# Last differential head scored by component, with the first output projection begun inside it

### What does this kernel compute?

```python
# differential attention, 8 heads, q/k in two components of 64, v of 128
sc = einsum('bqhcd,bkhcd->bhcqk', qb, k) * scale
p = softmax(sc, axis=-1)
p = p[:, :, 0] - lam * p[:, :, 1]
o = einsum('bhqk,bkhd->bqhd', p, v)
o = rmsnorm(o, subln_g) * (1.0 - lambda_init)
o = o.reshape(b, s, DA_WIDTH) * silu(z)
x = x + gate * (o @ w_out0)          # out0; then rmsnorm, and the latent (MLA) input projection
...
mod = (silu(c_2) @ w_ada_2 + b_ada_2)  # 6 x 1024 columns, made in "units" of 384 beside other work
```

### Which lines change?

The last head gets functions of its own. Scores, maxima, exponentials are done by component, each with its own two banks, and the combination of a query tile is done one query tile later. The load of the last quarter of the first modulation (`gate_b`) goes to another place, and its products start at query tile 3 instead of 1. Before the head's last gating, ScalarE and VectorE split the gated outputs of heads 0 to 6, and TensorE multiplies them (7 of the 8 slices of the sum) with the first two weight tiles of `out0`; the 8th slice follows. Unit 0's products are made before the last gating, from a buffer that comes free early. The other units come one weight tile later, and unit 6 moves behind the first two tiles of the latent input projection. Each load of a weight tile is issued before the load of a unit.

```diff
-    gate_b = view(h_at, NT, HALF)
+    gate_b = view(h_at + NT * S, NT, HALF)
...
-    mix_stage = [view(at, NT, MCH) for at in (sc_at + 2 * S, g_at, g_at + 5 * S)]
+    mix_stage = [view(at, NT, MCH) for at in (sc_at, g_at, g_at + 5 * S)]
...
             if self.units:
-                for sm, v in self.src_ready:
-                    wait(e, sm, v)
+                e.wait_ge(*self.first_unit_free)
                 mix_load(e, 0, MIX_A)
-                e.wait_ge(self.gl, self.bg + self.kt)
-                mix_load(e, 1, MIX_B)
+                for n in range(6):
+                    e.wait_ge(s["ws_low"], self.tile + n + 1)
+                    e.dma_start(self.raw(n % 2), self.w[:, :, (n + 2) * P:(n + 3) * P]).then_inc(self.full[n % 2], 16)
+                    if n == 1:
+                        e.wait_ge(self.gl, self.bg + self.kt)
+                        mix_load(e, 1, MIX_B)
+                    if n >= 2:
+                        e.wait_ge(s["md_acc"], MIX_M + n - 1)
+                        mix_load(e, n, (MIX_A, MIX_B)[n % 2])
+                mix_load(e, 6, MIX_C)
+                e.wait_ge(s["md_acc"], MIX_M + 6)
+                mix_load(e, 7, MIX_B)
+                return
             with e.Fori(0, 3) as it:
                 for j in range(2):
                     e.wait_ge(s["ws_low"], 2 * it + (self.tile + j + 1))
                     e.dma_start(self.raw(j), self.w[:, :, bass.ds(2 * P * it + (2 + j) * P, P)]).then_inc(self.full[j], 16)
-                    if self.units:
-                        e.wait_ge(s["md_acc"], 2 * it + (MIX_M + 1 + j))
-                        mix_load(e, 2 * it + (2 + j), (MIX_A, MIX_B)[j])
...
-            if self.b == 1:
+            if self.b < 2:
                 self.rest_pe(e)
+                self.unit_pe(e, 0)
...
-                    self.unit_pe(e, 2 * it + j)
+                    self.unit_pe(e, 2 * it + (j - 1))
             self.tile_pe(e, 6, 0)
-            self.unit_pe(e, 6)
+            self.unit_pe(e, 5)
...
-                mix_products(e, 0, MIX_A, 32)
-                with e.Fori(0, 3) as it:
-                    for j in range(2):
-                        self.tile_dve(e, 2 * it + j, j, True)
-                        mix_out(e, 2 * it + j)
-                        mix_products(e, 2 * it + (j + 1), (MIX_B, MIX_A)[j], 16 * it + (32 + 16 * j))
+                self.tile_dve(e, 0, 0, True)
+                with e.Fori(0, 2) as it:
+                    for i in range(2):
+                        self.tile_dve(e, 2 * it + (i + 1), 1 - i, True)
+                        mix_out(e, 2 * it + i)
+                        mix_products(e, 2 * it + (i + 1), (MIX_B, MIX_A)[i], 16 * it + (32 + 16 * i))
+                self.tile_dve(e, 5, 1, True)
+                mix_out(e, 4)
+                mix_products(e, 5, MIX_B, 64)
...
+        def pe_score(e, q, c):
+
+            if q == 0 and c == 0:
+                e.wait_ge(qkr, END + 1)
+                e.wait_ge(kcp, 2 * END + 2)
+            e.wait_ge(ex, part(q - 1, c) + 1 if q else 8 * END)
+            own = slice(64 * c, 64 * c + 64)
+            for n in range(2):
+                e.matmul(banks(2 * c + n), QHL[c][:, q * P:(q + 1) * P], KHH[c][:, n * HALF:(n + 1) * HALF],
+                         start=True, stop=False)
+            for n in range(2):
+                last = e.matmul(banks(2 * c + n), QHL[c][own, q * P:(q + 1) * P], KL[own, n * HALF:(n + 1) * HALF],
+                                start=False, stop=True)
+            last.then_inc(sc, 1)
+
+        def pe_last_head(e):
+            h, prev = END, END - 1
+            for q in range(8):
+                pe_score(e, q, 0)
+                if q >= 2:
+                    pe_trans(e, h, q - 2)
+                if q == 2:
+                    pe_v(e, h)
+                pe_score(e, q, 1)
+                if q == 0:
+                    pe_trans(e, prev, 7)
+                if q == 1:
+                    pe_pv(e, prev, 3)
+                if q == 2:
+                    pe_sumsq(e, prev, 1)
+                if q in (3, 5):
+                    pe_pv(e, h, (q - 3) // 2)
+                if q == 6:
+                    pe_sumsq(e, h, 0)
+            pe_pv(e, h, 2, False)
+            mod_pe(e, h + 3, PJ)
+            pe_trans(e, h, 6)
+            pe_trans(e, h, 7)
+            mod_pe(e, HEADS + 3, PJ, gate_b[:, 0, :], 4)
+            pe_pv(e, h, 3)
+            early_parts[0].early_pe(e, 0)
+            pe_sumsq(e, h, 1)
+            early_parts[0].early_pe(e, 1)
+
         def tensor(e):
             pe_first(e)
             pe_head(e, 0, None, 1)
             with e.Fori(1, HEADS - 1) as it:
                 pe_head(e, it, it - 1, it + 1)
-            pe_head(e, HEADS - 1, HEADS - 2, None)
-            pe_trans(e, HEADS - 1, 7)
-            mod_pe(e, HEADS + 3, PJ, gate_b[:, 0, :], 4)
-            pe_pv(e, HEADS - 1, 3)
-            pe_sumsq(e, HEADS - 1, 1)
+            pe_last_head(e)
...
+        def act_exp_part(e, q, c):
+            i = 2 * (q % 2) + c
+            e.wait_ge(mx, part(q, c) + 1)
+            e.activation(E1 if c else E0[q % 2], banks(2 * c, 2), ACT.Exp, bias=negmax[:, i:i + 1], scale=SCALE,
+                         accum_out=rowsum[:, i:i + 1]).then_inc(ex, 1)
+
+        def act_last_head(e):
+            h, prev, nxt = END, END - 1, early_parts[0]
+            for q in range(8):
+                act_exp_part(e, q, 0)
+                if q == 2:
+                    act_v(e, h)
+                act_exp_part(e, q, 1)
+                if q > 0:
+                    act_evac(e, h, q - 1)
+                else:
+                    act_evac(e, prev, 7)
+                if q == 1:
+                    act_o(e, prev, 1)
+                if q == 2:
+                    act_rstd(e, prev, 1)
+                if q in (3, 4):
+                    nxt.first_high(e, q - 3)
+                if q == 5:
+                    act_o(e, h, 0)
+                if q == 6:
+                    act_rstd(e, h, 0)
+            for k in range(3):
+                nxt.g_high(e, k)
+            act_evac(e, h, 7)
+            for k in range(3, 7):
+                nxt.g_high(e, k)
+            act_o(e, h, 1)
+            act_rstd(e, h, 1)
...
+        def dve_max_part(e, q, c):
+            i = 2 * (q % 2) + c
+            e.wait_ge(sc, part(q, c) + 1)
+            e.tensor_reduce(negmax[:, i:i + 1], banks(2 * c, 2), AX.X, ALU.max, negate=True)
+            e.drain()
+            e.tensor_scalar(negmax[:, i:i + 1], negmax[:, i:i + 1], SCALE, None, ALU.mult).then_inc(mx, 1)
+
+        def dve_probs_both(e, q):
+
+            i = 2 * (q % 2)
+            e.wait_ge(ex, part(q, 1) + 1)
+            e.reciprocal(rinv[:, 0:2], rowsum[:, i:i + 2])
+            e.drain()
+            e.tensor_tensor(rinv[:, 2:3], rinv[:, 1:2], neg_lam, ALU.mult)
+            e.tensor_scalar(E0[q % 2], E0[q % 2], rinv[:, 0:1], None, ALU.mult)
+            e.drain()
+            e.scalar_tensor_tensor(E0[q % 2], E1, rinv[:, 2:3], E0[q % 2], ALU.mult, ALU.add).then_inc(pr, 1)
+
+        def dve_last_head(e):
+            h, prev, nxt = END, END - 1, early_parts[0]
+            e.sem_inc(nxt.ev, 2)
+            for q in range(8):
+                dve_max_part(e, q, 0)
+                if q:
+                    dve_probs_both(e, q - 1)
+                if q == 2:
+                    dve_v(e, h)
+                dve_max_part(e, q, 1)
+                if q == 7:
+                    dve_gate(e, h, 0)
+                    dve_probs_both(e, 7)
+                if q > 0:
+                    dve_evac(e, h, q - 1)
+                else:
+                    dve_evac(e, prev, 7)
+                if q < 3:
+                    dve_mod(e, h, q)
+                if q == 3:
+                    dve_gate(e, prev, 1)
+                if 3 <= q <= 6:
+                    dve_last_gate(e, q - 2)
+            mod_out(e, h + 3, 24 + 3 * h, column["ada_b1"] + 3 * h, PJ)
+            nxt.first_low(e, 0)
+            dve_evac(e, h, 7)
+            mod_out(e, HEADS + 3, 20, column["ada_b0"] + 20, PJ, 4)
+            for k in range(7):
+                nxt.g_low(e, k)
+                if k == 3:
+                    nxt.first_low(e, 1)
+            mix_products(e, 0, MIX_A, 32)
+            dve_gate(e, h, 1)
...
+            mod_pe(e, MIX_M + 6, 4)
...
+            mix_products(e, 6, unit_at(6), 32 + 16 * unit_count(6))
...
-                if 2 <= i <= KP or KP + 2 <= i <= KP + 6:
+                if 1 <= i <= KP or KP + 2 <= i <= KP + 6:
...
-    out0 = OutProj("w_out0", 0, NT, 16, True, [], [(diff["pj"], 64)], [diff["gated"]], 16, H2, units=True)
+    early_out0 = []
+    diff = diff_attention(early_out0)
+    out0 = OutProj("w_out0", 0, NT, 16, True, [], [(diff["pj"], 64)], [diff["gated"]], 16, H2, 7, units=True)
+    out0.first_unit_free = diff["v_read"]
+    early_out0.append(out0)
```

More of the change, by code:

```diff
@@ L875, in vector @@
         def vector(self, e):
-            if self.b == 0:
-                e.sem_inc(self.ev, 2)
```

(25 more changed lines are left out.)

### Where does the old version spend its time?

How to read it: one execution, slowest core, us unless ns; L and a number is a source line. 1 busy time by engine, 2 the same in 40 slices (tenths; PEclk the granted TensorE clock), 3 DMA queues, 4 the chain that set the end, 5 groups by cost and what they waited for, 6 DMA issues and landing times.

```text
span 2971.6 us, 35330 instructions
## 1 busy us (share of the span) xinstructions
PE 2761.6 (93%) x13229; PEld 2193.1 (74%) x13229; DVE 1694.8 (57%) x2258; ACT 1330.9 (45%) x1906; POOL 0.2 (0%) x4
## 2 busy tenths in 40 slices
PE   6999999996899989999998899988799999999998
PEld 4777777774677767877876667666577878878787
DVE  7678888887676534444455635644764434434345
ACT  5666676663323234444443435655334323223233
POOL 0000000000000000000000000000000000000000
PEclk9999999997899989999999999999799999999999
DMA  7311111101445300000023210000211111111112
GB/s 257 103 35 50 44 34 49 49 28 56 163 135 176 118 16 10 16 6 9 13 93 116 64 29 22 24 13 15 99 36 50 44 48 48 46 48 41 51 39 85
DMA packets 218308, 176.76 MB, mean 59 GB/s; under 512 B 9610, under 2 KB 203106, under 8 KB 218210
## 3 DMA queue, kind: packets, MB, share of 16 engines
q1 hardware_dynamic: 216688, 171.07, 18.3%
q10 hardware_dynamic: 1522, 4.37, 0.4%
HBM read 158.12 MB, written 17.30 MB: 59 GB/s over the span
## 4 chain that ended last, share of the span: by engine, by line
PE 79%; DVE 8%; ACT 6%; DMA 2%; DVEq 2%; issue 2%; SPq 0%; ACTq 0%
PE PS L510 18%; PE PS L512 18%; PE PS L511 18%; PE PS L1295 4%; PE PS L1998 4%; PE PS L1268 2%; PE PS L1282 2%; PE PS L1272 1%; PE PS L1988 1%; PE PS L2489 1%; PE PS L2502 1%; PE PS L1959 1%; DMA gated<-in_w_ada 1%; PE PS L2513 1%; DVE rest L502 1%
## 5 line engine op out<-in xcount | busy, mean ns | idle before, releaser
L510 PE MATMUL PS<-h_high,w_high 128*128 128x512 f32 x2096 | 845.3, 403 | 46.7 <-DVE w_low L532 18.6
L511 PE MATMUL PS<-h_low,w_high 128*128 128x512 f32 x2096 | 825.5, 394 | 0.0
L512 PE MATMUL PS<-h_high,w_low 128*128 128x512 f32 x2096 | 825.0, 394 | 0.0
L510 PEld LDWEIGHTS PS<-h_high,w_high 128*128 128x128 f32 x2096 | 399.5, 191 | 148.1 <-issue 42.3
L512 PEld LDWEIGHTS PS<-h_high,w_low 128*128 128x128 f32 x2096 | 398.9, 190 | 86.1
L511 PEld LDWEIGHTS PS<-h_low,w_high 128*128 128x128 f32 x2096 | 399.9, 191 | 79.8 <-issue 1.3
L532 DVE TENSOR_TENSOR w_low<-raw_weights,w_high 128x1024 fp32r<-128x1024 f32 (+2 forms) x156 | 179.5, 1154 | 159.5 <-ACT w_high L527 158.5
L527 ACT ACTIVATE w_high<-raw_weights 128x1024 fp32r<-128x1024 f32 (+2 forms) x156 | 155.9, 1000 | 234.0 <-PE PS L512 231.7
L1372 ACT ACTIVATE residual<-PS,rest 128x1024 f32<-128x1024 f32 x128 | 141.5, 1111 | 179.0 <-DVE rest L1502 179.0
L3045 DVE SCALAR_TENSOR_TENSOR gated<-rest,gated 128x1024 f32<-128x1024 f32 x44 | 56.5, 1285 | 254.2 <-ACT gated L3013 254.2
L849 DVE SCALAR_TENSOR_TENSOR residual<-PS,rest,residual 128x512 f32 (+1 forms) x104 | 76.4, 749 | 155.6 <-PE PS L512 151.6
(11 more groups left out here) (359 smaller groups left out, 4168.9 us busy)
## 6 DMA issues: line engine op xcount, KB each, us to landing
raw_weights<-in_w_in SPq DMA_DIRECT2D x59, 512.0 KB, 4.1
raw_weights<-in_w_up SPq DMA_DIRECT2D x44, 512.0 KB, 3.9
gated<-in_w_ada SPq DMA_DIRECT2D x12, 1536.0 KB, 7.1
raw_weights<-in_w_out SPq DMA_DIRECT2D x24, 512.0 KB, 3.8
residual<-x_kept SPq DMA_DIRECT2D x3, 4096.0 KB, 14.0
rest<-in_ada_w SPq DMA_DIRECT2D x16, 576.0 KB, 4.9
activations<-in_ada_w SPq DMA_DIRECT2D x8, 1024.0 KB, 14.0
x_kept<-residual SPq DMA_DIRECT2D x2, 4096.0 KB, 13.2
```

The lines of the kernel that those rows point to most:

```text
L510: e.matmul(out_, wh[:, k, :], xh[:, k, cols], start=first, stop=False)
L511: e.matmul(out_, wh[:, k, :], xl[:, k, cols], start=False, stop=False)
L512: return e.matmul(out_, wl[:, k, :], xh[:, k, cols], start=False, stop=last_k)
```

### How fast was the old version?

| what | value |
|---|---|
| median of 3 runs | 2973.35 us |
| profiled execution, its span | 2973.39 us, 2971.6 us |
| TensorE busy over the span | 2761.6 us (93%) |
| VectorE, ScalarE busy over the span | 1694.8 us (57%), 1330.9 us (45%) |
| last head, first scores to last combination of probabilities | 680.98 to 763.1 us |
| TensorE busy in 692 to 718, 718 to 732, 732 to 745, 745 to 765 us | 13.47, 8.75, 9.40, 14.18 us |
| granted clock in these four | 0.70, 0.87, 0.78, 0.83 |
| TensorE busy, granted clock in 765 to 780 us | 6.86 us, 0.73 |
| first matmul of the third weight tile of `out0` | 806.58 us |
| TensorE busy, granted clock in 841 to 865 us (`out0`) | 24.00 us, 1.00 |

### What happened to the run time?

Change in run time: -0.23%.

The kernel takes 2966.73 us (median of 18 runs, 2960.52 to 2972.07); the kernel before takes 2973.41 us (18 runs). The ratio is 0.9977, 95% interval 0.997 to 0.9984: 6.7 us less, where 15 were forecast. The profiled execution has a span of 2965.5 us after 2971.6, so 6.1 us less.

A forecast was written before the change was run, and what follows sets the result against it. It took the change to act where TensorE isn't the limit: the last head and the step to the output projection. 14 + 6 - 4.5 = 15.5 us gained, so 2958 us, 8 times in 10 between 2947 and 2967.

The forecast's parts named there:

- The head: Last head: scores, maximum, exponential by component overlap the combination, gate load gets more time; 82 us become 68, 14 us gained.
- 62 us of VectorE's work: Last head: VectorE's own work that stays, maxima, combination, copy and modulation per query tile, with the gatings about 62 us.
- 6 us of stalls: Last head: 6 us added for stalls behind the value products.
- The step to the output projection: Last combination to third weight tile of the output projection: 43.5 us become about 38, 6 us gained.
- 31, 3 and 3 us: Same step: value product, 84 early and 12 left matmuls 31 us; lower clock 3; TensorE standing for third tile's split 3.
- Moving units and loads there gives nothing: Rest of the output projection: it is full of TensorE work, so moving units and loads there gives nothing.
- Unit 6 in the latent input projection: Unit 6's products, 0.4 + 4.8 us of VectorE, stand before the third latent weight tile's split: 4 to 5 us lost.
- The 2.5 us: Latent input projection, kernel before: TensorE already waited 2.5 us at the split of the third latent weight tile.

### Why was the prediction right in direction and wrong in size?

**The main cause.** The change gained 21.8 us up to the third weight tile of the first output projection and gave 14.6 us back behind it; with 1.1 us in code that it doesn't touch, 6.1 us less remained in the profiled executions, 6.7 us in the medians. The largest part given back, 6.7 us, is one load in the wrong place. The modulation of the second block is made in units, each from a load of 1.5 MB. Unit 7's load waits for unit 5's products, which the change makes one weight tile later, and it stands in the queue ahead of the first two weight tiles of the latent input projection. VectorE waited 5.6 us for those, ahead of taking out the last tile that the norm needs. With only these loads exchanged the stretch from the last weight tile of the output projection to the first matmul on normalized data went from 21.86 to 15.20 us, and the kernel took 2960.3 us (ratio 0.995, 0.9937 to 0.9963) instead of 2966.7 (0.997 to 0.9984).

**What the early matmuls were worth in all.** With the head's change alone, the early matmuls left out and the units where they were, the kernel took 2959.3 us, 7.4 us less than with the whole change. In that run's trace the step to the third weight tile takes 10.8 us more, and the four stretches behind it 16.3 us less. With the load of unit 7 put right the whole change took 2960.3 us, so even then no gain from the early matmuls, with the units that they move, is shown.

**The head: right in sum.** Forecast were 14 us, from the scores, maximum and exponential of one component running beside the combination, and from the later use of the gate's weights. The head went from 82.1 to 68.3 us, 13.9 less. With the head's change alone it took 68.2 us, and the kernel 2959.3 us (ratio 0.9954, 0.9941 to 0.9967). That the sum is right to 0.1 us is in part luck: the forecast had 62 us of VectorE's work and 6 us of stalls, and the trace has 57.8 us of busy VectorE and 10.5 us in which it isn't busy, 6.2 of them behind TensorE's transposes. TensorE's wait behind the exponentials fell by 7.0 us and the one behind the gate's weights by 9.3 us; no run separates what the order by component gave from what the load gave.

**The step to the output projection: right, a little low.** Forecast were 6 us, with 3 us of TensorE standing for the split of the third weight tile. Measured were 7.9 us (43.3 to 35.4 us) with a wait of 2.4 us. The forecast's terms, 31, 3 and 3 us, add up to 37 us and not to its 38; in the trace TensorE was busy for 32.0 us, where 34 were counted.

**"Moving units and loads there gives nothing": this step failed.** The forecast took from TensorE's full stretch in the output projection that neither later units nor another order of loads mattered, and didn't follow them to the end of the stretch. So it put their price at nothing, and the runs showed 2.8 and 6.7 us. Inside the stretch the cost was 2.8 us: 0.9 us of idle TensorE (60.60 busy of 61.47 us) and a granted clock of 0.97 where it was 1.00. At its end it was the 6.7 us above. Slack of 12 us between unit 7's load and the last weight tile (852.85 and 865.14 us) had shrunk to 1 us (846.14 and 847.12 us), since the tile began 18.0 us earlier and the load went out only 6.7 us earlier. No row of the profile before shows such a load as a wait.

**Unit 6 in the latent input projection: right in place and about in size.** Forecast were 4 to 5 us, from 5.2 us of products on VectorE ahead of the split of the third weight tile, for which TensorE was said to wait 2.5 us already. TensorE waited 5.4 us there; the stretch up to the third weight tile grew by 4.1 us and the next two tiles by 1.1, in sum 5.2 us. In those two tiles TensorE was busy throughout in both kernels (24.79 and 25.91 us), so their 1.1 us are a lower granted clock (0.93 and 0.89). The 2.5 us were misread: they end when ScalarE has read the first latent tile out of PSUM, and the split was done 0.7 us earlier. But the forecast's mechanism, the order of two pieces of VectorE work, is only half of it. With the split put ahead of unit 6's products, that wait fell to 2.5 us and another of 2.1 us came up where TensorE sums the next unit: 1.0 us was won over the 57.0 us, and the time was 2965.6 us (0.9966 to 0.9983). One unit more has to be made while TensorE works on these tiles; what it would take to hide it wasn't tried.

**The sum.** 14 + 6 - 4.5 = 15.5 us was forecast. Measured is 13.9 + 7.9 - 2.8 - 6.7 - 5.2 - 1.0 = 6.1 us, the last term from the code ahead of the head, which the change doesn't touch. Taking the missed term (2.8 + 6.7 us) out leaves 15.6 us. That this is the forecast's sum is chance in part: 1.9 us more in the step stand against 0.7 more lost at unit 6 and 1.0 in code that isn't touched. The range of 2947 to 2967 us holds the median of 2966.7 only at its edge, and of the 15.4 us between 2973.4 and 2958 us, 6.7 came. With unit 7's load and unit 6's products both put behind what is needed first, the kernel took 2958.1 us (0.9937 to 0.9963); that interval overlaps the one of the head's change alone (2959.3 us), so that a margin over it isn't shown.

### What carries over to other kernels?

When a stage is made earlier, look at every load behind it in the same queue: what it waits for, what stands behind it, and how much time lay between the two in the old trace. A load with slack belongs behind one that an engine needs sooner. And when work on a second engine is moved out of a stage where it was hidden, price it at the place where it lands, with the whole chain of units behind it: here swapping two items there turned a wait of 5.4 us into two of 2.5 and 2.1 us. Last, measure each part of a change by itself: here one part alone was faster than the whole.

### What did the runs show of the hardware that was not expected?

TensorE's clock fell after short waits, within a stretch that was otherwise full. After 12 us of matmuls back to back at one start per 0.23 us, six matmuls of one column and a wait of 2.44 us, the third weight tile's first matmuls began at that rate, and then, from 786.83 to 789.82 us, came one per 0.43 us:

```profile
785.65 0.49 PE L510 MATMUL PS<-h_high,w_high 128*128 128x512 f32 x1 [2.44 <-DVE w_low L532]
...
787.26 0.63 PE L512 MATMUL PS<-h_high,w_low 128*128 128x512 f32 x1
787.69 0.63 PE L510 MATMUL PS<-h_high,w_high 128*128 128x512 f32 x1
...
790.33 0.40 PE L511 MATMUL PS<-h_low,w_high 128*128 128x512 f32 x1
```

From 786.83 to 789.82 us the granted clock was 0.50, which is the level of 1.2 GHz, and behind it, to 800 us, 1.00, which is 2.4 GHz; some 7 matmuls 0.2 us longer each are 1.4 us for a wait of 2.4. By the Trainium skill ("TensorE: Matmul & The Clock Gate", Part 1, on the clock gate) the clock has just these two levels, and idling throttles it; its 426.7 ns from start to start for 512 columns at the lower level is what the trace has. The same price isn't paid each time. In the latent input projection the kernel before and the one with the head's change alone run the same instructions, with the same waits of 3.1 and 2.5 us. Behind the wait of 2.5 us their windows are, in this order:

```profile
907.40:912.00 4.60, 4.59 (x13) 3.69 (x14) 3.82 (x4) 2.89 (x3) 0.00 (x0) 0.63 1.01 381
896.15:901.00 4.85, 4.85 (x21) 4.03 (x22) 3.99 (x5) 2.89 (x3) 0.00 (x0) 1.00 1.02 384
```

The two weight tiles from there on took 24.79 us in the one and 23.16 us in the other, with TensorE busy throughout in both: 1.6 us for a fall of the clock that came behind one wait and not behind the other. What decides it, these runs don't show.
